# Two-phase MLP: corner sums ahead of weight splits on VectorE, input sums moved from GpSimd to VectorE, operand loads of the down phase issued by ScalarE

### What is the reference?

```python
def sq_relu_mlp(h, w1, w2):
    return jnp.square(jax.nn.relu(h @ w1)) @ w2

# in each of the two layers
f = sq_relu_mlp(rms_norm(h, mlp_pre_g[i]), mlp_w1[i], mlp_w2[i])
h = h + rms_norm(f, mlp_post_g[i])
```

### Which lines change?

On VectorE, in each round of the up phase, `corner` 11 moves ahead of the low part of the first weight block, `corner` 22 ahead of that of the second, and `corner` 12 ahead of the low part of the weight sums 2 and 4 and of B22. On ScalarE the three `kept` copies move ahead of parts that wait for GpSimd, and the high part of weight sum 3 moves behind corner 22; the order around the first round changes too. The eight input sums move from GpSimd's list to the head of VectorE's. GpSimd's two semaphores for weight sums become one that counts 2 for each preparation. In the down phase the loads of the operands of groups 2 to 6 are issued by ScalarE instead of SP, the loads of groups 0 and 1 stand elsewhere in SP's list, and the operands T3 and T4 get a semaphore of their own, for which product 7 waits instead of product 6.

```diff
-FIRST_OPS = ("B11", "T1", "B21")
+FIRST_OPS, LAST_OPS = ("B11", "T1", "B21"), ("T3", "T4")
...
 # SyncE
-                for q in range(PAIRS):
-                    last = q == PAIRS - 1
-                    if last:
-                        for op in ("B11", "T1", "T2"):
-                            operand(0, op)
+                for q in range(PAIRS - 1):
                     load(n + 2 * q + 4)
-                    if last:
-                        operand(0, "B21")
                     store(q + 2, "B11", "B22")
...
                     load(n + 2 * q + 5)
-                    if last:
-                        operand(0, "T4")
-                    store(q + 2, "B21", "T1", "T3", "T2", "T4")
-                order = ("B11", "T1", "T2", "B21", "T3", "B22", "T4")
-                for op in order:
-                    operand(1, op)
+                    if q < PAIRS - 2:
+                        store(q + 2, "B21", "T1", "T3", "T2", "T4")
                 n = plan.at[f"mlp{layer}.d"][0]
+                store(PAIRS, "B21")
+                operand(0, "B11")
+                store(PAIRS, "T1", "T3")
+                operand(0, "T1")
+                store(PAIRS, "T2", "T4")
+                operand(0, "T2")
+                operand(0, "B21")
+                load(n + 2)
+                operand(0, "T3")
+                operand(0, "B22")
+                store(PAIRS + 1, "B11", "B22")
+                load(n + 3)
+                operand(0, "T4")
+                store(PAIRS + 1, "B21", "T1", "T3", "T2", "T4")
                 for i in range(MLP_G - 1):
...
-                    more = i + 2 < MLP_G - 1
-                    for op in order:
-                        if op == "T2":
-                            load(n + MLP_T * i + 6)
-                        if more:
-                            operand(i + 2, op)
...
+                    load(n + MLP_T * i + 6)
                     load(n + MLP_T * i + 7)
 # GpSimd (the same loop now stands at the head of VectorE's list, with eng for pool and TT for tt)
-                for nth, (op, other, ready) in enumerate((("T1", (0, 1), 8), ("T3", (4, 1), 12), ("T2", (0, 0), 12),
-                                                          ("T4", (4, 1), 16))):
-                    for k in (0, 2):
...
-                        pool.wait_ge(x_scaled, 2 * KT * layer + ready)
...
-                        tt(here, in0, in1, ALU.subtract).then_inc(xt_raw, 1)
 # ScalarE
                     part_hi(q + 1, "B21")
+                    kept(q, "1", "11")
                     part_hi(q + 1, "T13")
-                    kept(q, "1", "11")
                     part_hi(q + 1, "T2")
+                    kept(q, "5", "22")
+                    part_hi(q + 1, "T4")
+                    kept(q, "6", "12")
                     if more:
                         block_hi(blocks_of(layer, q + 1)[0])
-                    kept(q, "5", "22")
-                    part_hi(q + 1, "T4")
-                    if more:
                         block_hi(blocks_of(layer, q + 1)[1], prep_no(layer, q + 1))
                     else:
                         down_hi(0, 0)
-                    kept(q, "6", "12")
+                    corner(q, "11")
+                    part_hi(q + 2, "B11")
                     if more:
-                        sums_hi(prep_no(layer, q + 1), sums_of(q + 1))
+                        sums_hi(prep_no(layer, q + 1), sums_of(q + 1), "24")
                     else:
                         down_hi(0, 1)
-                    corner(q, "11")
-                    part_hi(q + 2, "B11")
                     corner(q, "22")
                     part_hi(q + 2, "B22")
+                    if more:
+                        sums_hi(prep_no(layer, q + 1), sums_of(q + 1), "3")
                     corner(q, "12")
...
+                    if i + 2 < MLP_G - 1:
+                        for op in ("B11", "T1", "T2", "B21", "T3", "B22", "T4"):
+                            operand(i + 2, op)
 # VectorE
+                    corner(q, "2", "11")
                     if more:
                         block_lo(blocks_of(layer, q + 1)[0], x)
-                    corner(q, "2", "11")
+                    corner(q, "7", "22")
                     if more:
                         block_lo(blocks_of(layer, q + 1)[1], x)
                     else:
                         down_lo(0, 0)
                     part_lo(q + 2, "B11")
-                    corner(q, "7", "22")
+                    corner(q, "3", "12")
                     if more:
                         part_of_sums_lo(x, bufs, 0, "24")
                     part_lo(q + 2, "B22")
-                    corner(q, "3", "12")
...
 # TensorE
                             if p == "6":
-                                eng.wait_ge(other_ops_in[i % 2], 16 * 7 * nth)
+                                eng.wait_ge(other_ops_in[i % 2], 16 * 3 * nth)
+                            if p == "7":
+                                eng.wait_ge(last_ops_in[i % 2], 16 * 4 * nth)
```

More of the change, by code:

```diff
@@ L462, in build @@
         first_ops_in, other_ops_in = [sem(f"first_ops_in{k}") for k in range(2)], [sem(f"other_ops_in{k}") for k in range(2)]
+        last_ops_in = [sem(f"last_ops_in{k}") for k in range(2)]
         first_out, first_in = sem("first_out"), sem("first_in")
-        square_ready, acc_scaled = sem("square_ready"), sem("acc_scaled")
+        acc_scaled = sem("acc_scaled")
         pool_chain = sem("pool_chain")
-        w_sum, x_sum, x_hi, x_split = sem("w_sum"), sem("x_sum"), sem("x_hi"), sem("x_split")
+        x_sum, x_hi, x_split = sem("x_sum"), sem("x_hi"), sem("x_split")
         h_saved, h_back = sem("h_saved"), sem("h_back")
@@ L741, in operand @@
                     src, k = hid_store[i, STAGED.index(op)], 2 * (i % 2)
+                    landed = (first_ops_in if op in FIRST_OPS else last_ops_in if op in LAST_OPS else other_ops_in)[i % 2]
                     if op in B_AT:
                         first, e = B_AT[op]
-                        sp.dma_start(act[:, first + k:first + k + 2, :, E[e]].bitcast(F32), src).then_inc((first_ops_in if op in FIRST_OPS else other_ops_in)[i % 2], 16)
+                        sp.dma_start(act[:, first + k:first + k + 2, :, E[e]].bitcast(F32), src).then_inc(landed, 16)
                         return
                     for hl in range(2):
-                        sp.dma_start(moving(op, hl, k, 2).bitcast(F32), src[:, :, hl, :]).then_inc((first_ops_in if op in FIRST_OPS else other_ops_in)[i % 2], 16)
+                        sp.dma_start(moving(op, hl, k, 2).bitcast(F32), src[:, :, hl, :]).then_inc(landed, 16)
                 n = plan.at[f"mlp{layer}.u"][0]
@@ L753, in mlp @@
                     store(hp, "B11", "B22", "B21", "T1", "T3", "T2", "T4")
-                for q in range(PAIRS):
-                    last = q == PAIRS - 1
-                    if last:
-                        for op in ("B11", "T1", "T2"):
-                            operand(0, op)
+                for q in range(PAIRS - 1):
                     load(n + 2 * q + 4)
-                    if last:
-                        operand(0, "B21")
                     store(q + 2, "B11", "B22")
-                    if last:
-                        operand(0, "T3")
-                        operand(0, "B22")
@@ L766, in mlp @@
                     load(n + 2 * q + 5)
-                    if last:
-                        operand(0, "T4")
-                    store(q + 2, "B21", "T1", "T3", "T2", "T4")
-                order = ("B11", "T1", "T2", "B21", "T3", "B22", "T4")
-                for op in order:
-                    operand(1, op)
-                n = plan.at[f"mlp{layer}.d"][0]
+                    if q < PAIRS - 2:
+                        store(q + 2, "B21", "T1", "T3", "T2", "T4")
+                n = plan.at[f"mlp{layer}.d"][0]
@@ L774, in mlp @@
                 for i in range(MLP_G - 1):
+                    if i == 0:
+                        operand(1, "B11")
+                        operand(1, "T1")
+                        operand(1, "B21")
                     load(n + MLP_T * i + 4)
+                    if i == 0:
+                        operand(1, "T2")
+                        operand(1, "B22")
                     load(n + MLP_T * i + 5)
-                    more = i + 2 < MLP_G - 1
-                    for op in order:
-                        if op == "T2":
-                            load(n + MLP_T * i + 6)
-                        if more:
-                            operand(i + 2, op)
+                    if i == 0:
+                        operand(1, "T3")
+                        operand(1, "T4")
@@ L865, in hidden_sums @@
                     at = HIDDEN * layer + hp
-                    pool.wait_ge(squared, 4 * at + 3)
+                    pool.wait_ge(squared, 4 * at + layer + 3)
                     if hp == 0:
@@ L874, in hidden_sums @@
```

(65 more changed lines are left out.)

### What did one profiled run look like?

The page is one execution under the profiler, slowest core; times in us unless marked ns, Lnnn a source line. Parts: engine busy times, 40 slices in busy tenths (PEclk is TensorE's granted clock), DMA queues, the critical chain, the costliest instruction groups (busy, mean ns, idle before and its releaser), DMA issues.

```text
span 3211.8 us, 44831 instructions
## 1 busy us (share of the span) xinstructions
PE 3031.0 (94%) x17070; PEld 2453.7 (76%) x17070; DVE 1970.8 (61%) x2817; ACT 1390.8 (43%) x2556; POOL 768.6 (24%) x722
## 2 busy tenths in 40 slices
PE   8999999999888889999999999999999988989997
PEld 7788888887666677777888788888888766667776
DVE  7275656657655566677655566645665755556666
ACT  3435544446666411224111466644344666632111
POOL 0029200004555432330000121200000455533332
PEclk9999999999999999999999999999999999999999
DMA  3110420023555866522222222122002455586653
GB/s 129 40 40 21 140 97 27 27 79 146 221 216 201 323 249 229 196 106 73 99 98 97 94 60 62 47 96 86 27 27 79 164 213 212 210 327 231 237 194 125
DMA packets 167575, 428.90 MB, mean 134 GB/s; under 512 B 12128, under 2 KB 45168, under 8 KB 165616
## 3 DMA queue, kind: packets, MB, share of 16 engines
q1 hardware_dynamic: 128576, 386.79, 33.5%
q10 hardware_dynamic: 38832, 39.85, 3.7%
HBM read 286.08 MB, written 140.51 MB: 133 GB/s over the span
## 4 chain that ended last, share of the span: by engine, by line
PE 59%; DVE 11%; POOL 11%; ACT 7%; issue 5%; DMA 5%; SPq 0%; ACTq 0%; DVEq 0%; POOLq 0%
PE ps L2944 17%; PE ps L2960 14%; PE ps L3166 4%; PE ps L3167 4%; PE ps L3168 4%; DMA wraw<-wstream_dram 4%; POOL stagedf L871 2%; PE ps L3394 2%; POOL stagedf L877 2%; POOL wraw L890 2%; PE ps L3324 2%; DVE quads L2236 1%; ACT quads L1274 1%; PE ps L3016 1%; DVE work L1887 1%
## 5 line engine op out<-in xcount | busy, mean ns | idle before, releaser
L2944 PE MATMUL ps<-act,whi 128*128 128x512 f32 x2384 | 754.0, 397 | 10.7 <-DVE wlo L1871 5.2
L2944 PEld LDWEIGHTS ps<-act,whi 128*128 128x128 f32 x2384 | 445.6, 188 | 120.5 <-issue 13.1
L1871 DVE TENSOR_TENSOR wlo<-wraw,whi 128x1024 fp32r<-128x1024 f32 x255 | 319.1, 1253 | 254.5 <-ACT whi L985 173.3
L2944 PE MATMUL ps<-act,wlo 128*128 128x512 f32 x1192 | 467.9, 393 | 0.0
L2960 PE MATMUL ps<-act,whi 128*128 128x512 f32 x1376 | 371.0, 391 | 0.7 <-DVE work L2434 0.7
L1334 ACT ACTIVATE whi<-wraw 128x1024 fp32r<-128x1024 f32 x112 | 118.4, 1057 | 519.2 <-POOL wraw L890 452.0
L2319 DVE TENSOR_TENSOR work<-work,ps 128x512 f32<-128x512 f32 x360 | 242.6, 684 | 160.3 <-PE ps L3168 159.1
L2960 PEld LDWEIGHTS ps<-act,whi 128*128 128x128 f32 x1376 | 259.0, 188 | 57.0 <-issue 1.8
L985 ACT ACTIVATE whi<-wraw 128x1024 fp32r<-128x1024 f32 x148 | 155.9, 1057 | 309.1 <-DMA wraw<-wstream_dram 305.6
L3166 PE MATMUL ps<-act,whi 128*128 128x512 f32 x624 | 250.8, 402 | 30.9 <-DVE quads L2236 18.0
L2944 PEld LDWEIGHTS ps<-act,wlo 128*128 128x128 f32 x1192 | 224.5, 188 | 49.7
(11 more groups left out here) (386 smaller groups left out, 6337.5 us busy)
## 6 DMA issues: line engine op xcount, KB each, us to landing
wraw<-wstream_dram SPq DMA_DIRECT2D x260, 512.0 KB, 3.5
hid_store<-staged SPq DMA_DIRECT2D x196, 512.0 KB, 3.1
act<-hid_store SPq DMA_DIRECT2D x42, 1024.0 KB, 11.2
hresr<-hid_store SPq DMA_DIRECT2D x56, 512.0 KB, 10.3
qkvz<-work ACTq DMA_DIRECT2D x32, 512.0 KB, 2.6
work<-qkvz ACTq DMA_DIRECT2D x64, 256.0 KB, 3.3
tx<-hid_store SPq DMA_DIRECT2D x28, 512.0 KB, 7.7
act<-hid_store SPq DMA_DIRECT2D x28, 512.0 KB, 11.2
```

The source lines that it names most:

```text
L1871: TT(wlo[s][:], wraw[s][:], whi[s][:].bitcast(F32), ALU.subtract).then_inc(w_split, 1)
L2944: last = mm(out_of(u)[:, 0:width], (wlo if hl else whi)[s][:, at:at + P], rhs(kt, xp, e), start=kt == hl == xp == 0, stop=kt == kts - 1 an ...
```

### How fast was the old version?

| what | value |
|---|---|
| time, median of 3 runs | 3220.85 us (3214.83 to 3222.22) |
| profiled execution, its own time | 3213.58 us |
| its span | 3211.8 us |
| PE busy / PEld busy | 3031.0 us (94%) / 2453.7 us (76%) |
| DVE / ACT / POOL busy | 1970.8 (61%) / 1390.8 (43%) / 768.6 us (24%) |
| granted TensorE clock, mean | 0.986 |
| DMA | 428.90 MB, mean 134 GB/s |
| up phase of layer 0 / layer 1 | about 804 to 1097 us / about 2549 to 2843 us |
| 830 to 1095 us: PE, DVE, ACT, POOL busy | 232.01, 148.37, 166.62, 145.40 us of 265.00; granted clock 0.99, DMA share 0.60, 223 GB/s |

### What did the forecast say?

The prediction took a GpSimd, VectorE and ScalarE loop, not PE, to bound the up phase. Rounds 64 us, input sums 3 us and operand loads nothing gave 3220.85 - 67 = 3154 us, range 3128 to 3188 us.

### Did it help?

Faster: a run takes 4.1% less time than it did.

The changed kernel takes 3086.14 us, median of 4 runs (3082.95 to 3087.97), against 3219.39 us of the kernel before in the same session: ratio 0.9586, 95% interval 0.957 to 0.9603, or 133 us less. Forecast were 3154 us, range 3128 to 3188. The profiled execution took 3084.52 us with a span of 3082.5 us.

The account below looks back on a forecast made before the run.

Parts of the forecast that it names:

- a loop through GpSimd, VectorE and ScalarE: Up phase: this loop, not PE, sets 22.69 us a round; with corner 11 out it falls to 18.4 us.
- A round will take 19.8 us: Up-phase rounds: 2.9 us less in each of 11 rounds and 2 layers, 64 us in all.
- The floor of 19.0 us: Up-phase round if PE never waits: 84 matmuls at 0.226 us each.
- the 0.8 us allowed for leftover waits: Up-phase rounds: denser traffic leaves some waits, so 19.8 us expected a round against PE's 19.0.
- ScalarE's copies out of PSUM: Up phase: copies PE waits for, 25.5 us, now stand ahead of ScalarE's waits for GpSimd; no separate gain counted.
- The input sums leave GpSimd for a busy VectorE: Head of up phase: eight sums no longer precede the first round's chain on GpSimd; 3 us gained for both layers.
- The down phase gives nothing: Operand loads: groups 2 to 6 have a whole group of time, first ones still wait for late stores; zero gain.
- Strongest way to the other side: Down phase: ScalarE splits weights late, five groups per layer each lose 8 us of PE; about 3235 us; slower 0.04.

### Why was the prediction right about the loop and wrong about the size?

The change makes the kernel 133 us faster (3219.39 to 3086.14 us, ratio 0.9586, interval 0.957 to 0.9603). The main cause is the order on VectorE in the rounds of the up phase: its three corner sums (which add a second product to a copied first one) now stand ahead of the splits of weights that wait for GpSimd. With that order alone put back the changed kernel takes 3158.10 us, 72 us more, and with that order alone the kernel before takes 3152.30 us, 63.5 us less than its 3215.81 us beside it. Next comes the down phase: with its part undone the kernel takes 3126.41 us, 40 us more. The input sums back on GpSimd cost 16.8 us (3102.92), ScalarE's order in the rounds 7.5 us (3093.60). The four add up to 137 us against the 133 of the whole.

The prediction forecast the direction and the mechanism of the rounds, and missed the size by half: 67 us forecast, 133 measured, outside its range of 3128 to 3188 us. Point by point:

- *In the up phase a loop through GpSimd, VectorE and ScalarE, 22.69 us a round, holds PE, and taking a corner sum out of its tail lets it fall below PE's own pace.* Right. VectorE ran the corner sums, which need only products, behind the low part of a weight block, which needs GpSimd's last sum of the round. With the corners ahead, T13, GpSimd's first sum of a round, comes every 19.27 us, and PE is busy for 200.00 of 200 us in mid phase. With the old order put back the step is 22.47 us again. The prediction gave the gain to corner 11; both runs moved all three corners, so its own share is not shown.
- *A round will take 19.8 us, 64 us less over both layers.* Near, on the low side: the rounds take 19.32 us (212.5 / 11) and give 76.6 us. The floor of 19.0 us, taken from eight matmuls of the first product (0.226 us each), was 0.3 us too low, as the matmuls of a full round start 0.230 us apart (212.5 / 11 / 84); but the 0.8 us allowed for leftover waits never came.
- *ScalarE's copies out of PSUM, for which PE waited 25.5 us, go ahead of its waits for GpSimd.* True, and not the cause: with ScalarE's order put back the rounds are 19.91 us and the kernel loses 7.5 us. With VectorE's order put back and the copies still ahead, PE waited 25.2 us for the corners in their place. The name of a wait says where a loop reaches PE, not which link of it is too long.
- *The input sums leave GpSimd for a busy VectorE: 3 us for both layers.* This term was mis-sized, too small by far: put back on GpSimd they cost 16.8 us. Before, they ran on GpSimd up to 786.45 us, and only then could the hidden sums and weight sums of the first round start; the weight sums ended at 801.62 us. With the sums on VectorE GpSimd began the hidden sums at 777.62 us and ended the weight sums at 795.08 us. The way from the first product to the third corner of round 0 fell from 28.8 to 17.7 us, and with the sums on GpSimd again it is 24.7 us, so 7 of the 11 us are theirs. One of them takes 1.22 us on VectorE and took 2.42 us on GpSimd (medians of 16). The busy stretch of VectorE was looked at as a cost, while GpSimd's list was the path that ended last.
- *The down phase gives nothing: the loads of groups 2 to 6 have a whole group of time either way, and the first ones wait for late stores.* This step failed, by 40 us. Both halves of its reason held: with those loads issued by SP again the kernel takes 3083.87 us, the same, and PE still waits for the first operands (7.8 us in layer 0, 5.4 before). The Trainium skill says the same of the issuing engine (DMA: Bandwidth & Descriptors, section Issuing engines are not separate DMA queues): transfers started from ScalarE or SyncE end up on the same 16 DMA engines, and the saving is that of the sequencer's time. The run with SP issuing them agrees (3083.87 against 3086.14 us). But the sentence looked at the operands alone and not at what stands behind them in SP's list. Before, the seven operands of group 1 (7 MB) were issued ahead of the first weight loads of the same group, so the first of these went out 24.7 us after the first addition of group 0, and not 16.4 us after it as in the changed kernel. It landed 11.58 us after its issue, but that is not what differs: in the changed kernel it takes 10.4 us and the next one 11.56. Going out 8 us later, it held GpSimd's sums of that block, VectorE stood 7.78 us at its split of the block (behind the 20th addition of group 0), the PSUM banks were not emptied, and PE waited 8.8 us. With that order alone put back (the load 26.5 us after the first addition, the split waiting 13.55 us) group 0 takes 57.0 us in place of 43.2 and the kernel takes 3108.78 us, 22.6 us more. The place of VectorE's split of each group's fourth block, moved back by two additions by a line of the change that the prediction had not looked at, gives about 5 us (3090.99 us with the old place). The rest of the 40 us, some 13 us by subtraction, lies in the semaphore of the later operands, in SP's order for group 0 and in what these parts do together; it was not taken apart, and it is not shown which.
- *Strongest way to the other side: ScalarE, held at the loads' waits, splits weights late.* It did not happen. In the down phase of layer 0 of the changed kernel VectorE waited 1.1 us in all for a high part of a weight block by ScalarE.

One stretch got longer. From the third corner of the last round to the first addition of the down phase it takes 4.4 and 6.3 us more than before, in layers 0 and 1; with VectorE's old order, and so slower rounds, put back into the changed kernel it is 9.4 us in both layers in place of 13.1. How the faster rounds do this was not taken apart. DMA is full there, a share of 1.04 at 390 GB/s, but so it was before (1.03 from 1076 to 1092 us). The granted clock of the stretch is 0.90: behind the wait for the first operand the matmuls start 0.43 us apart from 1043.88 to 1048.15 us, at the half level (1.2 GHz).

```profile
1040.00:1083.00 43.00, 38.52 (x155) 30.85 (x156) 25.62 (x38) 10.43 (x15) 14.36 (x19) 0.90 1.04 390
```

The wait for the first operand, 7.8 us a layer, is the largest one left in the MLP. Part of the whole gain goes with the clock: the mean granted clock went from 0.986 to 0.992. As an estimate from these two rows, (1 - 0.986) x 3211.8 = 45 us of full-speed time were lost before and (1 - 0.992) x 3082.5 = 25 us after, some 20 us of the 129.

### What carries over to other kernels?

When an engine runs work of two chains in one list, put the piece that waits only for TensorE ahead of the piece that waits for the slow helper engine: moving the three 0.69 us additions of a round ahead of splits, and nothing else, took 2.8 us off each of 22 rounds. For a chain that repeats with a steady period, follow the chain round one period and add up what stands behind each wait; the wait at which TensorE notices it may name another engine's work. And for a DMA list, ask of each transfer that is moved what stands behind it, and which engine's list will stand still for the one that comes late; look at the time of issue first, and only then at the time to landing.

### What did the runs show of the hardware that was not expected?

- At the start of the down phase a 512 KB weight load took about three times its usual time, in both orders of SP's list: 11.58 us in the kernel before and 11.56 us with its order of group 1 put back (both behind 7 MB of operand loads), 10.4 and 11.56 us in the changed kernel, against a median of 3.5 us over the kernel; the DMA share was full (1.04 of 16 engines in the window above). The Trainium skill (DMA: Bandwidth & Descriptors, section Queues, rings and completion order) has it that each of the 16 DMA engines takes the descriptors of a queue in the order of its ring. The trace agrees: in the kernel before the last operand load, issued at 1115.57 us, landed at 1127.35 us and the weight load issued behind it at 1117.06 us landed at 1128.64 us.
- About the same idle time of TensorE in fewer and longer pieces went with a lower clock. With VectorE's order put back PE's waits from 830 to 1030 us were 20.1 us in 8 pieces of up to 3.2 us, and the granted clock of the stretch was 0.97; in the kernel before they were 22.6 us in 27 pieces of up to 1.3 us, and the clock 1.00. The two windows rows, the one of the run first:

```profile
830.00:1030.00 200.00, 179.87 (x746) 143.49 (x745) 116.62 (x115) 124.32 (x185) 109.04 (x63) 0.97 0.56 210
```

```profile
830.00:1030.00 200.00, 178.14 (x742) 137.34 (x743) 111.23 (x114) 126.06 (x185) 110.49 (x63) 1.00 0.57 212
```

  and PE's waits in the same window, of that run and then of the kernel before:

```profile
PE ps L3194 <- DVE quads L2254: 20.1, 8, 3.2
```

```profile
PE ps L3166 <- ACT quads L1307: 14.8, 18, 1.3
PE ps L3166 <- DVE quads L2236: 7.8, 9, 0.9
```

- GpSimd's T13, 128 x 1024, took 2.54 us in mid phase (at 899.46 us) and 7.25 us at 777.62 us in the changed kernel, while VectorE was busy with two-input work for 6.68 of 7.30 us. The same instruction was thus 2.9 times as long, and GpSimd's durations of one stretch did not carry to another. What lengthened it was not tested.
